# Minimum and maximum given to the page-number reads of the attention stage

## The diff under test

Each `value_load` of `load_tile` is given the smallest and the largest value that a page number may have. Nothing else is changed.

```diff
         if SK <= t < WV or SV <= t < CV:
             m, b = divmod(t - (SK if keys else SV), TS)
-            pages = [eng.value_load(PT[0:1, b * PAGES + 2 * m + e:b * PAGES + 2 * m + e + 1]) for e in range(2)]
+            pages = [eng.value_load(PT[0:1, b * PAGES + 2 * m + e:b * PAGES + 2 * m + e + 1], min_val=0, max_val=POOL - 1) for e in range(2)]
         if t < RING:
```

## The computation

```python
def gather_paged_rows(pool, page_table, new_rows, pos):
    bsz = pos.shape[0]
    past = page_table.shape[1] * PAGE_SIZE
    bi = jnp.arange(bsz)[:, None, None, None]
    gi = jnp.arange(N_KV_HEADS)[None, None, :, None]
    pc = jnp.clip(pos, 0, past - 1)
    page = page_table[bi, pc // PAGE_SIZE]
    from_pool = pool[page, pc % PAGE_SIZE, gi]
    ...

def slc_branch_paged(q, qpos, idx, ok, pool_k, pool_v, page_table, new_k, new_v):
    kpos = block_positions(idx)
    kg = gather_paged_rows(pool_k, page_table, new_k, kpos)
    vg = gather_paged_rows(pool_v, page_table, new_v, kpos)
    return gathered_attn(q, qpos, kg, vg, kpos, jnp.repeat(ok, SLC_BLOCK, axis=-1))
```

## Where the time went without the edit

| what | value |
|---|---|
| median of 3 runs | 3360.04 us (3356.65 to 3364.23) |
| the profiled execution's own time | 3364.23 us |
| span of the profile | 3362.3 us |
| TensorE matmul (PE) busy | 3258.6 us, 97% |
| VectorE (DVE) busy | 2033.9 us, 60% |
| ScalarE (ACT) busy | 1465.2 us, 44% |
| GpSimd (POOL) busy | 535.6 us, 16% |
| mean DMA rate | 181 GB/s |
| TensorE and DMA share, 2240 to 2280 us | 34.60 of 40 us busy; 0.91, 298 GB/s |

### One profiled run, no edit

How to read it: one execution, slowest core, us unless ns; L and a number is a source line. 1 busy time by engine, 2 the same in 40 slices (tenths; PEclk the granted TensorE clock), 3 DMA queues, 4 the chain that set the end, 5 groups by cost and what they waited for, 6 DMA issues and landing times.

```text
span 3362.3 us, 69593 instructions
## 1 busy us (share of the span) xinstructions
PE 3258.6 (97%) x27936; PEld 3110.6 (93%) x27936; DVE 2033.9 (60%) x2245; ACT 1465.2 (44%) x1941; POOL 535.6 (16%) x478
## 2 busy tenths in 40 slices
PE   7999999999999999999999999889999999999998
PEld 6888899999999999999999997755999999999997
DVE  6999888775655544555565545355565554455566
ACT  4555555543534333343454432243453433334443
POOL 5666566610000000000000005000000000000000
PEclk9999999999999999999999999999999999999998
DMA  6444544446565555655556558788555555565553
GB/s 180 135 139 140 157 149 152 148 131 194 162 188 170 187 182 177 182 171 189 179 175 188 180 177 282 250 295 280 188 179 178 181 181 181 177 180 181 182 174 116
DMA packets 384393, 608.44 MB, mean 181 GB/s; under 512 B 52537, under 2 KB 144986, under 8 KB 383882
## 3 DMA queue, kind: packets, MB, share of 16 engines
q1 hardware_dynamic: 360954, 555.84, 52.8%
q10 hardware_dynamic: 20176, 44.08, 4.0%
q0 software_dynamic: 3024, 5.22, 0.4%
HBM read 594.83 MB, written 26.94 MB: 185 GB/s over the span
## 4 chain that ended last, share of the span: by engine, by line
PE 74%; DVE 11%; issue 5%; POOL 4%; DMA 3%; ACT 2%; SPq 1%; ACTq 0%; POOLq 0%; DVEq 0%
PE psum L393 22%; PE psum L395 22%; PE psum L394 22%; DVE rows_rest L1326 2%; PE psum L2288 2%; DVE turned L1385 1%; PE psum L2298 1%; DMA w_raw<-in_cache_slc_k 1%; POOL prod_pool L1535 1%; PE psum L2336 1%; DVE state_ri L1393 1%; DVE w_rest L378 1%; POOL sines L1484 1%; PE psum L2186 1%; POOL b_pad L1524 1%
## 5 line engine op out<-in xcount | busy, mean ns | idle before, releaser
L378 DVE TENSOR_TENSOR w_rest<-w_raw,w_head 128x1024 fp32r<-128x1024 f32 x776 | 975.8, 1269 | 972.8 <-ACT w_head L374 971.9
L374 ACT ACTIVATE w_head<-w_raw 128x1024 fp32r<-128x1024 f32 x776 | 812.4, 1057 | 1050.8 <-PE psum L395 1032.6
L393 PE MATMUL psum<-act_head,w_head 128*128 128x264 f32 x4224 | 1206.8, 286 | 2.9 <-DVE act_rest L2720 2.9
L395 PE MATMUL psum<-act_head,w_rest 128*128 128x264 f32 x4224 | 1202.6, 285 | 0.0
L394 PE MATMUL psum<-act_rest,w_head 128*128 128x264 f32 x4224 | 1200.7, 284 | 0.0
L393 PEld LDWEIGHTS psum<-act_head,w_head 128*128 128x128 f32 x4224 | 797.6, 189 | 3.8 <-issue 3.3
L394 PEld LDWEIGHTS psum<-act_rest,w_head 128*128 128x128 f32 x4224 | 799.6, 189 | 0.2
L395 PEld LDWEIGHTS psum<-act_head,w_rest 128*128 128x128 f32 x4224 | 798.0, 189 | 0.0
L393 PE MATMUL psum<-hid_head,w_head 128*128 128x264 f32 x1408 | 401.0, 285 | 0.0
L395 PE MATMUL psum<-hid_head,w_rest 128*128 128x264 f32 x1408 | 400.6, 285 | 0.0
L394 PE MATMUL psum<-hid_rest,w_head 128*128 128x264 f32 x1408 | 399.9, 284 | 0.0
(11 more groups left out here) (416 smaller groups left out, 4138.0 us busy)
## 6 DMA issues: line engine op xcount, KB each, us to landing
w_raw<-in_ffn_w_gate SPq DMA_DIRECT2D x176, 512.0 KB, 4.2
w_raw<-in_ffn_w_up SPq DMA_DIRECT2D x176, 512.0 KB, 4.0
w_raw<-in_ffn_w_down SPq DMA_DIRECT2D x176, 512.0 KB, 3.6
w_raw<-in_cache_cmp_k SPq DMA_DIRECT2D x256, 128.0 KB, 2.6
w_raw<-in_cache_cmp_v SPq DMA_DIRECT2D x256, 128.0 KB, 2.6
w_raw<-in_ssm_w_glu SPq DMA_DIRECT2D x64, 512.0 KB, 4.1
w_raw<-in_ple_w_gate SPq DMA_DIRECT2D x64, 512.0 KB, 4.1
w_raw<-in_cache_slc_v SPq DMA_DIRECT2D x128, 256.0 KB
```

The lines of the kernel that those rows point to most:

```text
L374: nc.scalar.activation(WH[:, u.slot, :], RAW[:, u.slot, :], ACT.Copy).then_inc(head_done, 1)
L378: nc.vector.tensor_tensor(WL[:, u.slot, :], RAW[:, u.slot, :], WH[:, u.slot, :].bitcast(F32), ALU.subtract).then_inc(rest_done, 1)
L393: nc.tensor.matmul(o, WH[:, u.slot, w], heads[:, k, :], start=k == 0, stop=False)
L395: last = nc.tensor.matmul(o, WL[:, u.slot, w], heads[:, k, :], start=False, stop=k == UK * kunits - 1)
```

## Forecast, written ahead of the run

The prediction took SyncE's issuing queue as almost the bound among the value tiles: 15 us there plus 2 among the key tiles, 17 us, less a little for fewer stalls, 16 us slower, 3376 us, range 3366 to 3387.

## Measured

Slower: a run takes 0.98% more time than it did.

| | before | after |
|---|---|---|
| median, us | 3358.35 (4 runs) | 3394.46 (4 runs) |
| ratio, 95% interval | | 1.0098 (1.0084 to 1.0112) |
| span of the profiled execution, us | 3362.3 | 3391.4 |
| value tiles: first to last DMA issue, us | 115.2 | 142.5 |
| paged key tiles: first to last DMA issue, us | 148.7 | 151.2 |

The change made the kernel slower by 1.0%, about 33 us (0.0084 to 0.0112 of 3358 us is 28 to 38 us). The two medians lie 36 us apart; the ratio rests on more runs than the four behind each median, and the text goes by it. The forecast was 16 us, in a range of 3366 to 3387 us.

What follows compares the result with a forecast made beforehand.

Steps and rivals of the forecast that it cites:

- what is added, and that nothing is removed: Each page-number read gains a register operation of 151 ns and an assert of 18 ns; address work and DMA issue stay.
- the price of a check: On the issuing queue, each paged tile's two reads gain 338 ns, with the small gaps about 0.36 us.
- the size of the slack: Value tiles: SyncE's queue waits 7.6 us for TensorE in all, which the added 23 us eats first.
- that the queue was the bound all through: Value tiles: SyncE's queue is almost the bound, so about 15 us of added time lengthens the stretch and the span.
- The strongest way to the other side: Value tiles: DMA traffic and TensorE's prompt work set the pace; some 3 us show, 3363 us, no change (within 0.2%: 0.14).
- the key tiles: SyncE's 64 us of waits hide its half; ScalarE's DMAs start about 0.36 us later, priced at 1 to 3 us.
- the term for fewer stalls: Slower issue leaves fewer stalls behind full DMA engines: a little less than 17 us, giving 16 us.

## Looking back

### Why the prediction was right in direction and cause, and wrong in size

**The cause.** SyncE issues all 64 paged value tiles and its queue was nearly full there. The change puts two instructions behind every read of a page number, and the queue's time for a tile goes from 1.63 to 2.16 us; it becomes the bound, no longer waiting for TensorE at any of these tiles, and the stretch grows from 115.2 to 142.5 us, 27 of the measured 33 us. Three runs show it: with the checks on the value tiles alone the kernel was 27 us slower (20 to 34), with the checks on the key tiles alone 6 us (2 to 10), and with every check in place but the odd value tiles issued from ScalarE's queue the stretch was 118.0 us and the loss against the same split without checks 9 us.

**Right: what is added, and that nothing is removed.** The prediction took from the first stage that a bounded read brings a register operation of 151 ns and an assert of 18 ns and leaves the DMA's issue as it is. The trace after shows 152 and 18 ns at each of the 256 reads, and 333 ns for the DMA as before.

**Wrong: the price of a check.** The prediction added the two durations and a small allowance, 0.36 us for the two checks of a tile. The queue's repeat shows 2.16 - 1.63 = 0.53 us, and from read to read a check costs 0.55 - 0.30 = 0.25 us. What was left out, but for 0.02 us, are the gaps behind the new instructions, 0.04 to 0.05 us each, four of them in a tile: 0.19 us, more than half as much again as the 0.34 us of durations. With 0.53 us the prediction's own sum would have been 64 x 0.53 = 34 us, less the 7.6 us in which SyncE's queue waited for TensorE, 26 us, against 27 measured in the stretch; with 0.36 us it was 15. A kernel with one check in each value tile confirms the price: its queue repeats every 1.88 us, about halfway between 1.63 and 2.16, and it was 9 us slower (5 to 14), where the predicted price would have given 0 to 4. The price could have been read in the trace before: four checked reads of the first stage (line 944 of the kernel before, from 628 to 631 us),

```profile
L944 SPq TENSOR_LOAD <-page_table x4: 260/265/269, 628.5 to 630.2; - x4
```

start (630.2 - 628.5) / 3 = 0.57 us apart, against 0.30 us for the unchecked reads of the attention stage.

The Trainium skill, "Perfetto Trace Analysis", section Sequencer-only Instruction, says that the profile records an instruction of this kind from the start to the end of its execution alone, and that the semaphore push and the fetch and decode of the next lie outside. The chain over one value tile agrees in that its recorded instructions never touch: 0.03 to 0.05 us lie behind each, for which the profile names no wait.

**Right: the size of the slack. Wrong: that the queue was the bound all through.** The prediction subtracted the 7.6 us in which SyncE's queue waited for TensorE, and that bears out: after the change those waits are gone. It called the queue almost the bound in the whole stretch of value tiles. In the trace before, the chain of waits runs over the queue from 2232 to 2241 and from 2249 to 2267 us; from 2272.8 to 2332.3 us it runs over TensorE alone, and 6.8 of the 7.6 us lie there. With half the value tiles moved to ScalarE's queue and no checks, the time did not change (1.0002, 0.9992 to 1.0012), though SyncE's queue now waited 53.5 us; there ScalarE's own work held an issue up near the end (2321.5 to 2331.8 us), so that this run alone does not tell what else held the pace. The strongest way to the other side that the prediction named, DMA traffic and TensorE setting the pace, was thus true of TensorE in part of the stretch. It did not keep the time unchanged, because the queue lay only 7.6 us under it and the checks added 34. (That TensorE waited for tiles, which the prediction read from the waits of SyncE's queue, stands in TensorE's own: 8.0 us before, 23.3 after.)

**Too small: the key tiles.** SyncE and ScalarE share the paged key tiles. The prediction priced the checks there at 1 to 3 us, because SyncE's queue has 64 us of waits among them (2080 to 2200 us) that hide its half, and ScalarE's half would only start later. Alone they cost 6 us (2 to 10), an interval that still touches the predicted price. Measured from first to last issue, the key tiles took 143.9 to 148.7 us in the four traces without their checks (before, checks on the value tiles alone, one check for each value tile, half the value tiles on ScalarE's queue without checks) and 147.7 to 152.6 us in the three with them, 145.7 against 150.5 us on average; the two ranges overlap. The traces point to ScalarE's half, as the prediction had it. SyncE's queue still waited for TensorE at all 32 of its key tiles with the checks on the key tiles alone; its waits from 2040 to 2195 us, before and then in that kernel:

```profile
SPq L1911 <- PE psum L2288: 84.7, 32, 5.9
```

```profile
SPq L1911 <- PE psum L2288: 68.2, 32, 5.2
```

In the chain of waits over the key tiles ScalarE's queue has 6.6 to 7.0 us in the three kernels with checks there and 3.0 to 5.6 us in the four without (4.9 us before). No run put checks on one of the two halves alone.

**The sum.** Predicted: 15 us in the value stretch and 2 among the keys, less 1 for fewer stalls at the DMA issues, 16 us. Measured: 27 and 6, 33 us. The mechanism and its place were right; both terms were too small, the first by the gaps between the queue's instructions. Of the term for fewer stalls no run shows 1 us: the longest issue of a value tile's DMA took 1.24 us before and 1.39 us after, and the time of the issues beyond the usual 0.33 us came to 3.8 and 3.3 us in all.

### What to carry to other kernels

An engine's instruction queue is a resource like any other, though no busy column shows it: where one queue issues many transfers, take its repeat (from an issue to the same issue of the next tile) from the chain of waits and set it beside the pace of the stretch. Price an added queue instruction by the repeat of a place that already has it, not by its duration, since the gap behind it counts as well. A bounds check costs a kernel little where its queue waits for others, and nearly in full (27 of 64 x 0.53 = 34 us here) where the queue is the one that does not wait; there, the fix that the runs show is to share the issuing with a second queue.

### What the runs showed of the hardware

A checked read of a page number took about 0.55 us of SyncE's queue, an unchecked one about 0.30 us, and a 256 KB DMA with its address instructions 0.52 us (2248.05 to 2248.57 us in the kernel after); so there two reads, 1.1 us, cost the queue about as much as the two DMAs that they serve.

TensorE's granted clock from 2225 to 2340 us was 0.99 before and with the checks on the key tiles alone, 0.97 to 0.98 in both kernels with half the value tiles on ScalarE's queue and in the one with one check for each value tile, and 0.93 in the two kernels with two checks for each value tile on SyncE's queue, where TensorE had been waiting for tiles over and over (30 waits, 23.3 us in the kernel after). From 2270 to 2310 us it was 1.00 before and 0.87 after, a mean between the two levels, 2.4 and 1.2 GHz. What that alone cost was not separated; the queue's repeat accounts for most of the stretch by itself (64 x 2.16 = 138 of 142.5 us), and the queue did not wait for TensorE in it.
